# Hybrid decoder block on 8 cores: packed constants, two groups of x up front, u of S5 in column tiles, modulation spread into the heads

## The chip, the cores and the metric

The kernel runs on all 8 cores of one Trainium2 chip. Each core works on its own: core r takes batch r // 2 and one half of its 2048 tokens, so it owns 1024 tokens. The metric is the device time of the slowest core in microseconds; the median of three runs of the kernel before is 2160.23 us.

## The reference, cut to what matters

One layer, D = 2048, 4 batches of 2048 tokens, feed-forward width 5632. c gives six vectors of 2048 (shift, scale and gate for each half of the layer).

```
mod = silu(c) @ w_ada + b_ada;  sh1, sc1, g1, sh2, sc2, g2 = split(mod, 6)
h = rms_norm(x, norm1_w) * (1 + sc1) + sh1
q, k, v, g, u = split(h @ w_in)                  # 4 x 1024 and u: 1024
ret = group_norm(retention(rotary(q), rotary(k), v)); ret_out = silu(g) * ret   # 4 heads of 256
ssm = Re(C . scan(lam_bar, B_bar u)) + D u       # S5: 64 groups of 16 channels, 64 states each
ssm_g = gelu(ssm); ssm_out = ssm_g * sigmoid(ssm_g @ w_glu + b_glu)
x = x + g1 * (concat(ret_out, ssm_out) @ w_out)
h = rms_norm(x, norm2_w) * (1 + sc2) + sh2
x = x + g2 * ((silu(gate) * up) @ w_down);  out = rms_norm(x, final_norm_w)
```

Retention and the scan carry state over the tokens. A core with the second half of a sequence needs the state after the first half, so every core also computes h of the first 1024 tokens, and k, v and u of them; a mask (pmask) makes them zero on cores that own the first half.

## The kernel before

Everything is held transposed: features on partitions, tokens along the free dimension. h1p (prefix tokens) and h1m (own tokens) are bf16 tiles of 128 x 16 x 1024; x comes in four groups of 512 tokens (0 and 1 prefix, 2 and 3 own), each as four quarters of 1 MB. The weights lie in DRAM as float32 and are cast on the way into a ring of five slots of 1 MB, loaded from POOL's queue (pool_load, L465); a load into a slot waits until the block before it in that slot has been used. SP's queue loads x and the constants (sp_program, L398). The five engines run hand-written programs joined by semaphores; TensorE takes its work in the order of the list UNITS (L138), and a unit's PSUM bank is its place in that list modulo 8, so a unit also waits until the one eight places earlier has been emptied.

The stages, in order:

- Start. Unit ("ada", seg) multiplies silu(c), repeated to 32 columns, by eight blocks of w_ada; the four column tiles of 32 take 512 output features each (L654). Two segments, scale and shift of the first half, come here: ada 1, then the row sum of group 0 of x (tot1, L675), its broadcast (bc1, L680), then ada 0. VectorE computes S5's small constants in 31 dependent steps (prep, L1390).
- Prefix state. kv_units (L29): for each head h, kp and vp (k and v of the prefix, 128 tokens x 256 features per product, L690) and st, the state from them (L699). The order mixes heads 0 and 1 so that work on group 0 runs while group 1 of x is loaded and normalised. A group's x is squared on ScalarE (L905), added up on VectorE (L1139), and scaled and shifted by both into h1 (L1221, L917); groups 1 to 3 share one buffer, xb1, so each load waits for the scaling of the group before.
- S5. s5_units (L37): eight groups cc of 128 channels. u of a group is 4 products over 16 feature chunks (L708), each for 512 tokens. The scan works on blocks of 8 tokens: ScalarE writes u from PSUM into uM with the 8 positions of a block apart (u_out, L974), SP stores uM to DRAM (us, L430) and loads it back four times, 32 partitions each, into uR, where 4 of the 8 positions stand on the partitions (L436). Then sre and sim (L739) multiply uR by LBT; VectorE rotates the result by cs and sn (L1279 to L1286), scans it (L1293) and rotates back (L1307) with POOL's sums (L529, L531, L541). y adds two parts: inside the block, a block-diagonal matrix BD for each distance (bd, L726, masked on VectorE, L1268) times uM (L751), and the carried state, CLX times sbf (L757). VectorE adds D u in PSUM (skip, L1325), ScalarE takes the gelu (L1005). For the next group VectorE makes CLX (clx, L1230) and the argument of the tables (fgen, L1257), ScalarE the tables cs and sn (L991) and LBT (L985), the latter from a TensorE transpose (L719) of POOL's XE (L502). The other four segments of the modulation are computed here: two ap units a group (L666), each with two blocks of w_ada.
- Heads. head_units (L50), for each of four heads: q, k (L765), v and g (L774), the scores inside and across chunks (pd L784, po L794), the output o (L808 to L811), and the transpose (pe_tr, L818) of the gated, normalised result into mixT.
- Back. GLU (L839), where VectorE writes mixS = ssmg * sigmoid (L1454) in token order from data in block order; the output projection (L853), gate and up (L862), down (L871), norms and the output.

## Time and profile before

| | |
|---|---|
| median of 3 runs | 2160.23 us (lowest 2153.26) |
| the profiled execution | 2157.78 us, span of its slowest core 2156.5 us, all cores 2133.1 to 2156.5 |
| busy in the span | TensorE 1702.5 us (79%), VectorE 744.8 (35%), ScalarE 467.8 (22%), POOL 402.8 (19%) |
| granted TensorE clock, mean by core | 0.911 to 0.918 |
| mean rate of the DMA engines | 107 GB/s |
| the chain that ended last, by engine | TensorE 69%, DMA 13%, VectorE 6%, SP's queue 5%, issue 3% |

The span runs from the first to the last instruction of the slowest core, and shares refer to it. The chain is followed back from the last instruction to what released each step. A matmul row of the groups has the duration of one alone, though they are pipelined: their pace is read from the starts in a timeline. The idle time in brackets is that of the engine before the instruction, with what ended it.

### The profile page before, as it was taken

What the parts mean: (1) busy time and instruction counts of PE and PEld (TensorE: products, weight loads), DVE (VectorE), ACT (ScalarE), POOL (GpSimd) and SP (SyncE); (2) the same over time, 40 slices, a digit from 0 to 9 for tenths busy, and PEclk for the clock granted to TensorE, in tenths of its full rate; (3) what the DMA queues carried; (4) which work ended last, traced back from release to release, by engine and by line L of the source; (5) the groups of instructions that cost most, each with busy time, mean ns of one, the idle gap of its engine ahead of it and who ended that gap; (6) DMA issues with size and microseconds to landing.
All of it is one profiled execution on the core that took longest, in us unless ns stands there. A gap on an engine that the chain in (4) does not pass through costs nothing.

```text
span 2156.5 us, 25650 instructions; the slowest of 8 cores (2133.1 to 2156.5 us)
## 1 busy us (share of the span) xinstructions
PE 1702.5 (79%) x9800; PEld 896.7 (42%) x9800; DVE 744.8 (35%) x1075; ACT 467.8 (22%) x626; POOL 402.8 (19%) x468
## 2 busy tenths in 40 slices
PE   0014878545454579999889899999999999999995
PEld 0003666222222237776534344444444444444442
DVE  1043556666666652223645411011111111001245
ACT  1012445234333302322323300000000000001231
POOL 1000113555555532123100000000000000000112
PEclk9976889677767689999989999999999999999998
DMA  9957354366556564432698353443445444433886
GB/s 188 186 85 159 98 127 84 82 114 122 103 122 125 102 153 89 91 79 40 168 179 148 73 98 71 84 72 55 72 71 105 78 78 78 77 67 69 153 152 186
DMA packets 50342, 230.99 MB, mean 107 GB/s; under 512 B 6960, under 2 KB 15920, under 8 KB 30768
## 3 DMA queue, kind: packets, MB, share of 16 engines
q0 software_dynamic: 27792, 179.35, 47.2%
q1 hardware_dynamic: 22432, 50.01, 7.4%
q8 instruction: 81, 1.33, 0.2%
q14 instruction: 37, 0.30, 0.0%
HBM read 396.10 MB, written 12.58 MB: 190 GB/s over the span
## 4 chain that ended last, share of the span: by engine, by line
PE 69%; DMA 13%; DVE 6%; SPq 5%; issue 3%; ACT 2%; POOL 2%; DVEq 0%; ACTq 0%; POOLq 0%
PE psum L862 28%; PE psum L871 14%; PE psum L853 5%; PE psum L774 5%; PE psum L765 5%; PE psum L708 4%; DMA uR<-us 4%; PE psum L690 3%; DMA us<-uM 3%; DMA xb<-xT 3%; SPq L406 2%; DMA ring<-w_u 1%; SPq L408 1%; DMA ring<-w_ada 1%; DVE mixS L1454 1%
## 5 line engine op out<-in xcount | busy, mean ns | idle before, releaser
L862 PE MATMUL psum<-h,ring 128*128 128x512 bf16 x2816 | 610.6, 380 | 9.3 <-ACT sgb L1102 9.3
L862 PEld LDWEIGHTS psum<-h,ring 128*128 128x128 bf16 x2816 | 275.8, 98 | 343.6 <-issue 13.0
L871 PE MATMUL psum<-act,ring 128*128 128x512 bf16 x1408 | 304.5, 379 | 2.1 <-DVE act L1514 2.1
L1514 DVE TENSOR_TENSOR act<-psum,sgb 128x512 bf16<-128x512 f32 x88 | 60.8, 691 | 532.2 <-PE psum L862 529.0
L871 PEld LDWEIGHTS psum<-act,ring 128*128 128x128 bf16 x1408 | 137.5, 98 | 168.9 <-issue 3.6
L1102 ACT ACTIVATE sgb<-psum 128x512 bf16<-128x512 f32 x88 | 52.4, 597 | 688.1 <-PE psum L862 687.6
L1458 DVE SCALAR_TENSOR_TENSOR x<-psum,g,x 128x512 f32<-128x512 f32 x96 | 72.0, 750 | 289.6 <-PE psum L871 229.4
L690 PE MATMUL psum<-ring,h1p 128*128 128x256 bf16 x1024 | 122.6, 285 | 8.0 <-DMA ring<-w_in 6.0
L474 POOL DMA_DIRECT2D ring<-w_gu x44 | 23.2, 528 | 541.6 <-PE psum L862 449.0
L765 PE MATMUL psum<-h1m,ring 128*128 128x512 bf16 x512 | 113.8, 385 | 10.4 <-DMA ring<-w_in 10.4
L739 PE MATMUL psum<-uR,LBT 128*128 128x256 bf16 x128 | 28.1, 413 | 117.9 <-DMA uR<-us 106.3
L690 PEld LDWEIGHTS psum<-ring,h1p 128*128 128x128 bf16 x1024 | 104.7, 102 | 27.3 <-issue 11.4
L774 PE MATMUL psum<-ring,h1m 128*128 128x256 bf16 x1024 | 113.1, 273 | 0.0
L774 PEld LDWEIGHTS psum<-ring,h1m 128*128 128x128 bf16 x1024 | 99.8, 98 | 11.7
L474 POOL DMA_DIRECT2D ring<-w_dn x48 | 25.3, 528 | 349.6 <-PE psum L871 216.7
L654 PE MATMUL psum<-ring,crep 128*32 128x512 bf16 x128 | 15.4, 602 | 84.7 <-DMA ring<-w_ada 66.3
L765 PEld LDWEIGHTS psum<-h1m,ring 128*128 128x128 bf16 x512 | 50.4, 99 | 72.2 <-issue 14.4
L853 PE MATMUL psum<-mixS,ring 128*128 128x512 bf16 x256 | 61.8, 385 | 17.0 <-DVE mixS L1454 17.0
L1071 ACT ACTIVATE sqr<-x 128x512 f32<-128x512 f32 x60 | 37.8, 630 | 170.0 <-DVE x L1458 170.0
L708 PE MATMUL psum<-h1p,ring 128*128 128x512 bf16 x256 | 66.6, 421 | 9.6 <-DMA ring<-w_u 9.6
L739 PEld LDWEIGHTS psum<-uR,LBT 128*128 128x128 bf16 x128 | 17.8, 144 | 131.6 <-issue 124.5
L981 ACT ACTIVATE uM<-psum,pmask_sb 128x512 bf16<-128x512 f32 x16 | 40.5, 2565 | 141.9 <-PE psum L708 141.9
(209 smaller groups left out, 1862.8 us busy)
## 6 DMA issues: line engine op xcount, KB each, us to landing
ring<-w_ada POOLq DMA_DIRECT2D x48, 1024.0 KB, 14.0
ring<-w_gu POOLq DMA_DIRECT2D x44, 1024.0 KB, 8.2
ring<-w_dn POOLq DMA_DIRECT2D x48, 704.0 KB, 7.3
ring<-w_in POOLq DMA_DIRECT2D x24, 1024.0 KB, 14.0
xb<-xT SPq DMA_DIRECT2D x16, 1024.0 KB, 16.0
ring<-w_out POOLq DMA_DIRECT2D x16, 1024.0 KB, 9.5
x<-xmT SPq DMA_DIRECT2D x4, 2048.0 KB, 16.7
out<-x SPq DMA_DIRECT2D x32, 256.0 KB, 4.0
```

Source lines behind the costliest of these rows:

```text
L474: e.dma_start(out=ring_view(t, block), in_=block_of(d, block)).then_inc(s.ring[i % NRING], 16)
L690: ins = e.matmul(p[:, 256 * u:256 * u + 256], t.h1p[:, kc, c], w[:, kc, :], start=(kc == 0), stop=(kc == 15))
L708: ins = e.matmul(p, w[:, kc, :], h1_of(t, g)[:, kc, :], start=(kc == 0), stop=(kc == 15))
L739: ins = e.matmul(p[:, 256 * k:256 * k + 256], t.LBT[r][:, q, he, :], t.uR[:, q, 1 - he, :], start=(he == 0), stop=(he == 1))
L765: ins = e.matmul(p, w[:, kc, 128 * half:128 * half + 128], t.h1m[:, kc, tok(g)], start=(kc == 0), stop=(kc == 15))
L774: ins = e.matmul(p[:, 256 * u:256 * u + 256], t.h1m[:, kc, c], w[:, kc, :], start=(kc == 0), stop=(kc == 15))
L853: ins = e.matmul(p, w[:, ft % 2, fc, :], src, start=(n == 0), stop=(n == 15))
L862: ins = e.matmul(p, w[:, int(kind == "up"), kc, :], t.h2[:, kc, tok(g)], start=(kc == 0), stop=(kc == 15))
L871: ins = e.matmul(p, w[:, k, :], t.act[:, k, tok(g)], start=(k == 0), stop=(k == 21))
L1102: e.activation(t.sgb[k % 2][:], p, AF.Silu).then_inc(free_of(s, unit), 1)
L1458: e.scalar_tensor_tensor(t.x1[:, k, tok(g)], p, gate[:, k:k + 1], t.x1[:, k, tok(g)], op0=ALU.mult, op1=ALU.add).then_inc(free_of(s, unit), 1)
L1514: e.tensor_tensor(t.act[:, f % 22, tok(g)], p, t.sgb[k % 2][:], op=ALU.mult).then_inc(free_of(s, ("up", f, g)), 1)
```

## The change

- Constants: the separate small loads become four tensors, cpack, spack, qpack and ptab; identb is made by a ScalarE copy. SP loads cpack, group 0 of x, spack, group 1 of x, qpack, ptab, with no wait.
- Groups 0 and 1 both have a buffer of their own, are normalised before the prefix (pre1), and the prefix units run head by head: kp x4, vp x4, st. TensorE's first units are tot1 0, bc1 0, ada 1, tot1 1, bc1 1, ada 0. Groups 2 and 3 follow during the prefix, in buffer xb1.
- u of S5: a unit is now (cc, q), 32 of the 128 channels and all 2048 tokens that the half blocks need. Four column tiles e4 of 32 take the same weights and read h1 in steps of 8 tokens, each at another position in the block, so that PSUM already has uR's layout. ScalarE copies it to one of two uR buffers. uM, the store to DRAM and the reload are gone.
- BD becomes TW, made in column tiles (tw, 64 matmuls of 32 columns) with D on its diagonal (dmat), and y multiplies TW by uR in 48 matmuls of 128 columns. bd's mask and skip are gone.
- One ap unit a group stays in S5 (ap 0 to 7); ap 8 to 15 stand in the heads, after po and after g of each head.
- The own tokens are in block order from the transposes on: tr is four matmuls a unit that write PSUM with a step, in four units a head; mixS, x and out are contiguous in that order, and the host permutes the tokens of x and out.
- The ring: w_u takes halves of slot 4 during S5, the w_ada blocks of ap the other four; POOL issues each load as soon as its slot's unit stands ahead in the order.

```diff
 # order
+    for h in range(4):
+        u += [(w, h, q) for w in ("kp", "vp") for q in range(4)] + [("st", h)]
...
-        u += fill[0] + [("ap", 2 * cc)] + fill[1] + fill[2] + [("ap", 2 * cc + 1)] + fill[3] + [("y", cc, 0), ("y", cc, 1)]
+        u += fill[0] + fill[1] + [("ap", cc)] + fill[2] + fill[3] + [("y", cc, 0), ("y", cc, 1)]
...
-FRONT = [("ada", 1), ("tot1", 0), ("bc1", 0), ("ada", 0)] + kv_units() + s5_units() + head_units()
+FRONT = [("tot1", 0), ("bc1", 0), ("ada", 1), ("tot1", 1), ("bc1", 1), ("ada", 0)] + kv_units() + s5_units() + head_units()
 # sp_program
+    e.dma_start(out=t.cpack[:], in_=d.cpack[:]).then_inc(s.d_c, 16)
+    for g in range(4):
+        for q in range(4):
+            if g > 1:
+                if g == 2:
+                    e.wait_ge(s.h1a, 8 + 2 * q + 2)
+                    e.wait_ge(s.h1d, 8 + 2 * q + 2)
+                elif q < 3:
+                    e.wait_ge(s.scl, 4 * q + 4)
+                else:
+                    freed_wait(e, s, ("bc1", 2))
+            x = t.xb0 if g == 0 else t.xb1
+            e.dma_start(out=x[:, 4 * q:4 * q + 4, :], in_=d.xT[g, :, 4 * q:4 * q + 4, :]).then_inc(s.d_x[4 * (g % 2) + q], 16)
+        if g == 0:
+            e.dma_start(out=t.spack[:], in_=d.spack[:]).then_inc(s.d_s5, 16)
+        elif g == 1:
+            e.dma_start(out=t.qpack[:], in_=d.qpack[:]).then_inc(s.d_s5, 16)
+            e.dma_start(out=t.ptab[:], in_=d.ptab[:]).then_inc(s.d_tab, 16)
...
-        e.dma_start(out=d.us[cc % 2].rearrange("f q x -> q f x"), in_=t.uM[cc % 2][:].rearrange("p a b -> p (a b)")).then_inc(s.d_us, 16)
-        for e4 in range(4):
-            e.dma_start(out=t.uR[32 * e4:32 * e4 + 32, :, :, :].rearrange("p q h c -> p (q h) c"), in_=src[:, :, 3 - e4, :]).then_inc(s.d_ur, 16)
 # pe_program, u
-                ins = e.matmul(p, w[:, kc, :], h1_of(t, g)[:, kc, :], start=(kc == 0), stop=(kc == 15))
+                x = t.h1[:, :, kc, :].rearrange("p a (c h j) -> p h a c j", h=2, j=4)
+                for e4 in range(4):
+                    ins = e.matmul(p[32 * e4:32 * e4 + 32, :], w[:, kc, 32 * q:32 * q + 32], x[:, :, :, :, 3 - e4], start=(kc == 0), stop=(kc == 15))
 # tw instead of bd
-                ins = e.matmul(p, flat(t.X0[r][:]), t.CLX[cc % 2][r][:, 4 * b:4 * b + 4].rearrange("p e q a b -> p (e q a b)"), start=(r == 0), stop=(r == 1))
+            for k in range(2 if b < 2 else 4):
+                q, n, w = (2 * b + k, 8, 256) if b < 2 else (k, 4, 128)
+                for r in range(2):
+                    for e4 in range(4):
+                        ins = e.matmul(p[32 * e4:32 * e4 + 32, w * k:w * k + w], t.X0[r][:, q].rearrange("p a b -> p (a b)"),
+                                       t.CLX[cc % 2][r][:, e4:e4 + n, q].rearrange("p e a b -> p e (a b)"), start=(r == 0), stop=(r == 1))
 # y
-                        e.matmul(p[:, (i0 - 4 * b2) * 128:512], t.BD[:, dd, :], t.uM[cc % 2][:, i0 - dd:i0 - dd + n, 128:256], start=(dd == 0), stop=False)
+                                e.matmul(p[32 * q:32 * q + 32, o], t.TW[:, at:at + 32], t.uR[cc % 2][:, q, 256 * h + 128:256 * h + 256], start=(i == 4 * b2 and h == 0), stop=False)
 # pe_tr
-    for i in range(8):
-        ins = e.transpose(ptb[:, 128 * i:128 * i + 128], t.rtok[:, i, 128 * dc:128 * dc + 128], t.identb[:])
+    o = p.rearrange("p (i c) -> p c i", i=8)
+    for k in range(4):
+        ins = e.matmul(o[:, 16 * k:16 * k + 16, :], t.rtok[:, 4 * half + k, 128 * dc:128 * dc + 128], t.identb[:], start=True, stop=True)
 # act_program: u_out; the prefix order
+        p = full_wait(e, t, s, unit).rearrange("p (h a c) -> p a h c", h=2, a=2)
+        e.activation(o[:, 0], p[:, 0], AF.Copy, scale=t.pmask[:, 0:1]).then_inc(s.ys, 1)
+        e.copy(o[:, 1], p[:, 1]).then_inc(free_of(s, unit), 1)
...
+    v_prefix(0, 0)
+    squares(2, 0, 8); v_prefix(0, 1); squares(2, 8, 16); v_prefix(0, 2); v_prefix(0, 3); state(0)
 # dve_program: the start, the S5 loop
-    prep(e, t, s)
-    ada_out(0)
     mean1(0)
     diag1(0)
+    for k in range(16):
+        add1(1, k)
+    pre1(0)
+    prep(e, t, s)
+    ada_out(0)
+    mean1(1)
+    diag1(1)
+    pre1(1)
...
         scan(cc, 1); rotated(cc, 1)
-        ap(2 * cc)
         if cc < 7:
             clx(cc + 1); fgen(cc + 1)
-        ap(2 * cc + 1)
-        skip(cc, 0); skip(cc, 1)
-            bd(cc + 1, 0); bd(cc + 1, 1)
+            ap(cc)
+            dmat(cc + 1)
+            for b in range(3):
+                tw(cc + 1, b)
 # dve_back
-        o = t.mixS[:, co, :].rearrange("p (c i) -> p i c", i=8)[:, 4 * g:4 * g + 4, :]
-        e.tensor_tensor(o, a, b, op=ALU.mult).then_inc(s.ms, 1)
+        e.tensor_tensor(t.mixS[:, co, tok(g)], t.ssmg[:, co, tok(g)], t.sgm[i % 2][:], op=ALU.mult).then_inc(s.ms, 1)
```

## Rows read from the trace of the kernel before

**Rows 1.** Windows by stage: us, busy of each engine (instructions), granted clock, DMA share, GB/s
```profile
0.00:165.40 165.40, 19.21 (x139) 5.50 (x139) 37.93 (x80) 21.83 (x34) 14.18 (x31) 0.92 0.83 154
165.40:353.60 188.20, 138.88 (x1118) 117.21 (x1119) 97.72 (x157) 77.64 (x136) 36.15 (x46) 0.83 0.49 115
353.60:392.90 39.30, 15.77 (x87) 7.49 (x86) 11.10 (x12) 16.11 (x11) 6.58 (x8) 0.77 0.55 107
392.90:757.00 364.10, 191.32 (x1457) 93.28 (x1458) 242.55 (x295) 129.37 (x90) 192.49 (x175) 0.72 0.57 112
...
789.80:1041.60 251.80, 251.80 (x1896) 179.84 (x1897) 68.56 (x148) 61.80 (x107) 58.51 (x66) 0.99 0.41 78
1041.60:1088.70 47.10, 28.93 (x148) 13.53 (x146) 43.72 (x36) 16.25 (x22) 9.71 (x13) 0.85 0.95 249
...
1202.30:2156.50 954.20, 920.58 (x4255) 417.11 (x4252) 167.97 (x232) 111.48 (x176) 61.04 (x98) 0.98 0.48 90
```

**Rows 2.** Timeline of TensorE in the start: start us, us, instruction, idle before it
```profile
34.87 1.04 PE L654 MATMUL psum<-ring,crep 128*32 128x512 bf16 x8 [8.70 <-DMA ring<-w_ada]
...
66.25 1.05 PE L654 MATMUL psum<-ring,crep 128*32 128x512 bf16 x8 [5.52 <-DMA ring<-w_ada]
...
104.74 1.84 PE L675 MATMUL psum<-onef,acc 128*128 128x1 f32 x8 [31.55 <-DMA vinv_sb<-vinv]
130.43 2.05 PE L680 MATMUL psum<-dg,onef 128*128 128x512 f32 x2 [23.85 <-DVE dg L1151]
...
158.30 1.04 PE L654 MATMUL psum<-ring,crep 128*32 128x512 bf16 x8 [5.84 <-DMA ring<-w_ada]
```

**Rows 3.** Timeline of SP's queue in the start
```profile
10.08 6.31 SPq L406 DMA_DIRECT2D rnw_sb<-rnw  x1
...
40.61 20.47 SPq L406 DMA_DIRECT2D vinv_sb<-vinv  x1
```

**Rows 4.** Timeline of ScalarE: squares of the second group of x
```profile
193.75 1.15 ACT L905 ACTIVATE sq<-xb 128x512 f32<-128x512 f32 x2 [7.76 <-DMA xb<-xT]
...
203.26 1.15 ACT L905 ACTIVATE sq<-xb 128x512 f32<-128x512 f32 x2 [6.50 <-DMA xb<-xT]
```

**Rows 5.** Timeline of TensorE in the prefix
```profile
278.72 24.62 PE L690 MATMUL psum<-ring,h1p 128*128 128x256 bf16 x224
315.30 3.57 PE L699 MATMUL psum<-vtok,ktok 128*128 128x256 bf16 x16 [11.96 <-ACT vtok L946]
```

**Rows 6.** Timeline of TensorE in an S5 period
```profile
601.53 3.57 PE L739 MATMUL psum<-uR,LBT 128*128 128x256 bf16 x16 [14.38 <-DMA uR<-us]
...
610.28 3.63 PE L708 MATMUL psum<-h1p,ring 128*128 128x512 bf16 x16
...
617.30 1.05 PE L666 MATMUL psum<-ring,crep 128*32 128x512 bf16 x16
...
644.71 3.30 PE L739 MATMUL psum<-uR,LBT 128*128 128x256 bf16 x16 [4.76 <-ACT LBT L989]
```

**Rows 7.** Groups by line: out<-in, shapes, count, busy us, mean ns, idle before
```profile
L1514 DVE TENSOR_TENSOR act<-psum,sgb 128x512 bf16<-128x512 f32 x88 | 60.8, 691 | 532.2 <-PE psum L862 529.0 <-ACT sgb L1102 3.2
...
L981 ACT ACTIVATE uM<-psum,pmask_sb 128x512 bf16<-128x512 f32 x16 | 40.5, 2565 | 141.9 <-PE psum L708 141.9
...
L1454 DVE TENSOR_TENSOR mixS<-ssmg,sgm 128x512 bf16<-128x512 bf16 x16 | 37.1, 2674 | 0.0
```

**Rows 8.** Timelines of VectorE, ScalarE and POOL in the same S5 period
```profile
603.63 0.69 DVE L1279 TENSOR_TENSOR w<-psum,cs 128x512 f32<-128x512 f32 x1 [11.75 <-PE psum L739]
...
633.48 2.10 DVE L1263 SCALAR_TENSOR_TENSOR fr<-fr,fm 128x1024 f32<-128x1024 f32 x1
...
642.52 1.94 ACT L989 COPY LBT<-psum 128x1024 bf16<-128x1024 bf16 x2
...
635.71 1.26 POOL L523 TENSOR_TENSOR XE<-pb,pb 64x512 bf16<-64x512 f32 x1
```

**Rows 9.** Timeline of TensorE at the start of the output projection
```profile
1088.70 3.17 PE L853 MATMUL psum<-mixS,ring 128*128 128x512 bf16 x8 [17.00 <-DVE mixS L1454]
```

More of the change, by code:

```diff
@@ L349, in ring_view @@
 def ring_view(t, block):
-    r = t.ring[SLOT_OF[block][0]]
+    n = RING_SLOT[block]
+    r = t.ring[min(n, 4)]
     kind = block[0]
@@ L610, in rotate3, with pool_back @@
     e.tensor_tensor(o[:, 1, tok(g)], t.rt[2][:], t.rt[3][:], op=ALU.add).then_inc(s.rota, 1)
-def pool_back(nc, d, t, s):
+def pool_back(nc, d, t, s, blocks):
     e = nc.gpsimd
-    for block in back_blocks()[NRING - 1:]:
+    for block in blocks:
         pool_load(e, d, t, s, block)
@@ L679, in pe_program @@
             p, full = open_bank(unit)
[L680 removed]
+            e.matmul(p, t.onef, t.dg1[:].rearrange("p a b -> p (a b)"), start=True, stop=True).then_inc(full, 1)
         elif kind in ("kp", "vp"):
```

564 lines of the change are left out of this document (272 added, 292 removed).

## The prediction

> **What bounds the kernel now.** I read the stages first, then what each waits for. The table of stretches [rows 1] cuts the 2156.5 us of the slowest core into: the start, before the first product of the prefix (165.4 us); the prefix state (188.2); the way into the S5 groups (39.3); seven S5 periods (364.1, 52.0 each); four retention heads (251.8, TensorE busy throughout); the GLU (47.1, of which TensorE works 28.9); and the back (954.2, TensorE 920.6). The back and the heads are bound by TensorE. The change doesn't touch the back's matmuls; everything it can gain lies in the first 790 us and in the GLU.
>
> In the start the DMA engines are the full resource (share 0.83 [rows 1]). One 2 MB block of w_ada comes some 9.7 us after the other while quarters of x come beside it, and 6.6 us after it once they are in [rows 2]. So a block costs about 6.3 us and a quarter of x (1 MB) 3 us. Then TensorE stands before the first row sum until a constant has landed (104.74), and before the broadcast behind it until 130.43; the ring is full, three of sixteen blocks are still to come, and the last is used at 158.30 [rows 2]. The constants are late because from its 13th load on SP's queue takes 5 to 20 us for most of the small ones [rows 3]. In the prefix each next group of x is awaited: its quarters land about 10 us apart while weights load beside them [rows 4], and the state product of one head waits 11.96 us; between, 224 matmuls take 24.62 us, 0.110 each [rows 5]. In S5 the first product of a period waits for the reload of u (14.38 us) or, where that came early, for LBT (4.76), and then the period was 644.71 - 601.53 = 43.2 us [rows 6].
>
> **The change part by part.**
>
> Start. 26 small loads on SP become four (0.4, 0.85, 0.6 and 1 MB), and the four quarters of the second group are loaded before the last two. With the eight quarters these are 12 issues, as many as SP put out before its first long one [rows 3]. POOL loses the load of identb, ScalarE gets a copy (under 1 us). The bytes ahead of the last w_ada block: 16 x 6.3 = 101, eight quarters 24, constants 2.9 MB at 3 = 9, and some 6 for the first issue: 140 us. TensorE now waits for the first row sum and broadcast before it uses any w_ada block. That stops the ring from about 50 to 60 us, but SP's quarters fill the engines then. The second group's row sum stands on VectorE behind 16 products of 128x512 (about 10 us by [rows 7]) and the 31 small steps of S5's constants (some 16 of the 37.9 us that VectorE works in this stretch [rows 1]), until about 106 us; its broadcast is ready at 110, when five blocks are still in flight, so nothing is lost. Then the transpose, the modulation and the first weights: first product at 147 instead of 165.4, **18 us less**.
>
> Prefix. 1024 matmuls x 0.110 = 112.6; four states, about 9 with their cold starts; first microseconds at the low clock 2. The third group of x can only be issued when the second has been used, from 149 us on, against four weight blocks in flight: at 9.3 us a pair its last quarter lands near 184 [as in rows 4]. Head 0 is through at 175; v's and k's last quarters stand behind the squares of that quarter on ScalarE and VectorE, so the first state is ready at 191: 16 us stall. The next two states wait about 5 and 2 us behind the shifts. 147 us in all instead of 188.2: **41 less**. This ends at 294.
>
> u. This is the open price. Before: 64 matmuls of 128x512, 16 in about 3.5 us [rows 6], 14 us a group. Now 256, each 32 columns wide, four beside each other, each reading h1 in steps of eight bf16 (16 bytes). For four such tiles with contiguous operands there is a row: 16 in 1.05 us [rows 6], 0.98 without the lap with what follows, 0.061 each; 256 are 15.7 us. That is the low end (below it nothing, it is TensorE's full rate). No row shows TensorE reading in steps. The nearest by step is VectorE's write of mixS, also in 16-byte steps, 2674 ns against 691 for a contiguous 128x512 [rows 7], 3.9 times; ScalarE's uM, in 512-byte steps, takes 2565. That gives 60.5 us as the high end. One row is nearest in engine and direction, the other in step; I take the value between them in ratio, twice: 31.3 us. The Trainium skill, page "SBUF — State Buffer", section "Door 1: The DMA port swizzle", says that SBUF has lines of 16 bytes, that full speed needs two hits in a line, and that each crossing pays. By that rule every element of the new operand pays, and the low end is out; mixS agrees as a write, and no row here shows a read.
>
> Into S5. Removed are the store and the reload of u. u of group 0 starts at 294; ScalarE's emptying is now contiguous, two halves of some 0.4 us instead of 2565 ns [rows 7], then LBT 1.9 [rows 8]: the first S5 product at 294 + 31.3 + 0.8 + 1.9 = 328, 34 instead of 39.3 us: **5 less**. VectorE's and POOL's preparation (memsets a third longer, CLX, tables, XE) is through by 306.
>
> S5 period. With the DMA gone, the next chain ends: products start on VectorE at 603.63 and its tables' argument is done at 635.6; ScalarE then makes the tables, the gelu, and LBT, ending at 644.46 [rows 8]; the next product follows. That is the 43.2 of [rows 6]. Of it one addition (0.6) moves behind. POOL's XE ends at 636.97 [rows 8], 1.3 us after VectorE, and ScalarE's tables cover it. The new VectorE work (diagonal 0.7, two casts 0.8, three additions 1.5) comes while ScalarE makes tables, gelu and LBT, 8.8 us; two masks and two D-terms (2.7) leave. The 64 small TW matmuls and the 48 of y (32 columns wide, 128 or 256 long: 2 to 3 us by the 0.061 for 512) stand where four of bd and 24 of y stood, inside the 43 us in which TensorE works 27 [rows 1]. Of four w_ada blocks a period two remain. u at 31.3 ends, counted from the first S5 product, at 1.8 + 31.3 + 1 (ap) = 34; its emptying stands before the tables on ScalarE: 34.7 + 8.8 + 0.3 = 43.8, with a cold start 44.5. Seven periods 311.5 instead of 364.1: **52.5 less**. POOL's loads between its two sums now wait for the ap in the middle of u, about 2 us, which the same 8.8 us cover. The last group has no u and stays at 32.8.
>
> Heads. Eight ap units (16 matmuls of 0.061, 0.98 each) come out of cover into a stretch with TensorE full [rows 1]: 7.8 us. Their 16 blocks make eight blocks of 6.3 us a head, 50 of 66 us, against a DMA share of 0.41 now, and each has a ring turn of five blocks; I cost them at nothing; if POOL, which issues them between rotations, is late, a head loses some 6 us. VectorE has them in idle time. The transposes of a head, 16 of 128 columns, 0.9 us at half the 0.110 of 256 columns, now write PSUM in steps; between 0 and three times more (the factor 3.9), I take 1 each: 4. **12 more.**
> The Trainium skill, page "PSUM — Partial Sum Buffer", section "Specifications (TRN2)", says that any non-contiguous pattern slows matmuls significantly; the sum by its rule is nearer the high end, 11 us, and no row shows it.
>
> GLU. 16 writes of mixS, each holding back the next but one, hold up the output projection until 1088.70, idle 17.00 [rows 9]. Contiguous they take about 0.69 [rows 7], below TensorE's 28.9 / 16 = 1.8 a unit [rows 1], so TensorE's 28.9 and one transpose decide. The load of x and w_out has 17 us less room; I give back 1: **16 less.**
>
> Sum: -18 -41 -5 -52.5 +12 -16 = -120.5. The profiled execution took 2157.8 (span 2156.5), the median is 2160.2, which I keep as the base: 2040 us.
>
> **The rivals.**
> *u as fast as contiguous* (15.7). For it: four column tiles already read four different operands at full rate [rows 6]. Then the first S5 product comes 15.6 us earlier and the period is VectorE's and ScalarE's 42.5: 7 x 2 = 14 more. 2010 us.
> *u at the price of mixS's step.* TensorE becomes the bound of S5. Period 1.8 + 60.5 + 1 + 0.6 + 8.8 + 0.3 = 73: seven cost 511 instead of 364, +147; the entry 63, +24; with -18 -41 +12 -16 this is +108: 2268 us, slower. It decides from a u of 47 us a group (three times) on: 8 u is what every period and the entry carry, and there gain and loss are equal. For it: [rows 7], 3.9 times with the very step. Against: those are writes of single 2-byte elements by other engines. By the Trainium skill's rule on lines, above, this direction is right and its size open.
> *u about three times* (42 to 52 us): within 2% of before, 2117 to 2203.
> *The front doesn't deliver*: the five weight blocks and the third group of x collide as before [rows 4], and the new order, which gives a head's states no other group to work on, turns the stall of 16 into 40 or more; two thirds of the 59 us are lost: 2079.
> That the change doesn't do what it says: the store and reload are deleted, so at least that wait must go.
>
> **How the numbers follow.** Twice, hidden: 0.38. Contiguous speed: 0.25. Poor front: 0.09. These three are faster by over 2% (about what a measurement can tell from no change): 0.72. Three times: 0.10, the same. 3.9 times: 0.18, slower. The range reaches from the clean case less 15 us (front stalls absent), 1995, to 2175, which takes in most of the threefold case and leaves the 3.9 case out. The likeliest case alone is 2015 to 2065.
>
> **What would show it.** The first prefix product near 147, its end near 294; 256 u matmuls a group in about 31 us (16: contiguous; 60: mixS's price); S5 periods of 44 with ScalarE's LBT as the last wait, or, if I am wrong, TensorE busy with u and VectorE waiting for it; heads of 68 to 69 us each; the output projection starting 30 us after the GLU. I am wrong first of all if u's matmul takes over 180 ns.

## The result and the profile of the changed kernel

The changed kernel takes 2275.19 us (median of four runs, 2273.72 to 2275.98) against 2155.41 for the kernel before beside it (2153.26 to 2160.23). The ratio, with its 95% interval, is 1.0525 (1.0489 to 1.0561): the change is slower by 5%. In some executions of any kernel one die, sometimes both, shows a lower granted clock and the time is some per cent longer; all medians, ranges and ratios from here on leave these out. I had forecast 2040 us in a range of 1995 to 2175: the forecast was wrong in sign, and the time fell near the second rival, 2268 us. The profiled execution took 2273.7 us, its slowest core's span 2272.7.

The table of stretches of the changed kernel, in the columns of [rows 1]:

```profile
0.00:152.80 152.80, 21.31 (x149) 7.99 (x149) 59.07 (x114) 31.84 (x52) 13.63 (x29) 0.71 0.96 192
152.80:314.10 161.30, 132.56 (x1112) 113.33 (x1116) 83.15 (x137) 63.83 (x113) 31.70 (x43) 0.90 0.56 124
314.10:374.90 60.80, 60.31 (x338) 12.21 (x338) 8.01 (x9) 9.90 (x15) 12.10 (x11) 1.00 0.08 16
374.90:876.80 501.90, 462.52 (x3372) 108.48 (x3373) 192.68 (x299) 79.58 (x118) 145.68 (x159) 0.98 0.20 39
876.80:906.40 29.60, 17.30 (x197) 8.46 (x196) 21.57 (x37) 1.09 (x2) 16.24 (x17) 0.85 0.29 50
906.40:1169.60 263.20, 263.19 (x2024) 184.92 (x2025) 75.89 (x160) 62.80 (x113) 67.31 (x83) 0.99 0.76 137
1169.60:1200.00 30.40, 29.79 (x148) 14.29 (x147) 18.23 (x36) 15.55 (x23) 7.92 (x12) 1.00 1.01 234
1200.00:1320.00 120.00, 116.09 (x533) 52.64 (x532) 53.29 (x81) 33.59 (x52) 8.44 (x16) 0.99 1.02 190
```

Against [rows 1]: the start -12.6 us, the prefix -26.9, the way into S5 +21.5, the seven periods +137.8, the last S5 group -3.2, the heads +11.4, the GLU -16.7, and the output projection with its norm +4.5 (from its first matmul to that of the next stage 117.9 instead of 113.5). The sum is +115.8; the spans differ by 116.2. Everything that the change was made to shorten is shorter except the place where u is made, and there the loss (159.3 us) is more than twice all the gains (59.4).

What fills it is one line. In the page's groups of instructions (line, engine, operation, shapes, count, busy us, mean ns, idle before) and in TensorE's timeline of the second S5 period:

```profile
L713 PE MATMUL psum<-h,ring 128*32 128x512 bf16 x2048 | 464.0, 1079 | 0.0
```
```profile
443.93 3.37 PE L749 MATMUL psum<-uR,LBT 128*128 128x256 bf16 x16 [4.45 <-ACT LBT L1004]
447.23 28.98 PE L713 MATMUL psum<-h,ring 128*32 128x512 bf16 x128
476.01 1.07 PE L669 MATMUL psum<-ring,crep 128*32 128x512 bf16 x16
476.89 28.98 PE L713 MATMUL psum<-h,ring 128*32 128x512 bf16 x128
505.67 0.87 PE L763 MATMUL psum<-uR,TW 128*32 128x128 bf16 x48
...
515.74 3.30 PE L749 MATMUL psum<-uR,LBT 128*128 128x256 bf16 x16 [5.80 <-ACT LBT L1004]
```

u's 128 matmuls take 28.98 us, 0.226 each; the ap unit between them, in the same tiles but with a contiguous moving operand, takes 1.07 us for 16 (1.05 in [rows 6]). A single u matmul lasts 1079 ns. This period is 71.8 us (the seven average 71.7), of which TensorE works 66. The wait named ahead of the next product, LBT, is only the tail: ScalarE had waited for u (464.9 us over the eight groups), so its tables, gelu and LBT start when u ends.

### The profile page after: what moved, and what is told of

Same layout as the page of the kernel before. It is cut to its first block, busy times and chain, and to the rows that moved or that the text cites. A ratio compares the mean times of both kernels' runs of the same rounds, so it can differ in the third digit from the quotient of the medians.

```text
span 2272.7 us, 30232 instructions; the slowest of 8 cores (2259.3 to 2272.7 us)
## 1 busy us (share of the span) xinstructions
PE 2022.1 (89%) x12104; PEld 918.8 (40%) x12104; DVE 678.2 (30%) x1099; ACT 409.1 (18%) x660; POOL 363.6 (16%) x466
## 4 chain that ended last, share of the span: by engine, by line
PE 82%; DMA 6%; ACT 4%; DVE 4%; issue 2%; another core or an unknown queue 1%; POOL 0%; DVEq 0%; ACTq 0%; SPq 0%; POOLq 0%
PE psum L875 27%; PE psum L713 20%; PE psum L884 13%; PE psum L786 5%; PE psum L777 4%; PE psum L866 4%; PE psum L693 3%; DMA xb<-xT 3%; DMA ring<-w_out 1%; PE psum L749 1%; DVE acc L1155 1%; DMA ring<-w_ada 1%; PE psum L852 1%; ACT LBT L1004 1%
## 5 line engine op out<-in xcount | busy, mean ns | idle before, releaser
L875 PE MATMUL psum<-h,ring 128*128 128x512 bf16 x2816 | 611.2, 381 | 9.3 <-ACT sgb L1118 9.3
L713 PE MATMUL psum<-h,ring 128*32 128x512 bf16 x2048 | 464.0, 1079 | 0.0
L875 PEld LDWEIGHTS psum<-h,ring 128*128 128x128 bf16 x2816 | 276.1, 98 | 343.9 <-issue 13.8
L713 PEld LDWEIGHTS psum<-h,ring 128*32 128x32 bf16 x2048 | 70.8, 115 | 369.1 <-issue 367.9
L1548 DVE TENSOR_TENSOR act<-psum,sgb 128x512 bf16<-128x512 f32 x88 | 60.8, 692 | 532.8 <-PE psum L875 529.6
L777 PE MATMUL psum<-h,ring 128*128 128x512 bf16 x512 | 113.8, 385 | 12.3 <-DMA ring<-w_in 12.3
L693 PE MATMUL psum<-ring,h 128*128 128x256 bf16 x1024 | 118.5, 280 | 4.9 <-DMA ring<-w_in 4.9
L786 PE MATMUL psum<-ring,h 128*128 128x256 bf16 x1024 | 113.3, 273 | 0.0
L693 PEld LDWEIGHTS psum<-ring,h 128*128 128x128 bf16 x1024 | 103.0, 101 | 21.3 <-issue 6.9
L786 PEld LDWEIGHTS psum<-ring,h 128*128 128x128 bf16 x1024 | 100.0, 98 | 13.4 <-issue 1.7
L997 ACT ACTIVATE uR<-psum,cpack_sb 128x256 bf16<-128x256 f32 x32 | 15.2, 474 | 464.9 <-PE psum L713 464.9
L777 PEld LDWEIGHTS psum<-h,ring 128*128 128x128 bf16 x512 | 50.5, 99 | 73.7 <-issue 15.9
L500 POOL DMA_DIRECT2D ring<-w_ada x48 | 25.9, 543 | 298.3 <-PE psum L669 114.2
L1307 DVE TENSOR_TENSOR fr<-qpack_sb,cpack_sb 128x512 f32<-128x512 f32 x8 | 6.3, 794 | 203.8 <-ACT cs L1015 203.6
L1155 DVE TENSOR_TENSOR acc<-acc,sq 128x512 f32<-128x512 f32 x60 | 42.9, 716 | 76.7 <-ACT sq L918 71.9
```

The costliest lines, as they stand in the source:

```text
L500: e.dma_start(out=ring_view(t, block), in_=block_of(d, block)).then_inc(s.ring[RING_SLOT[block]], 16)
L693: ins = e.matmul(p[:, 256 * u:256 * u + 256], t.h1p[:, kc, c], w[:, kc, :], start=(kc == 0), stop=(kc == 15))
L713: ins = e.matmul(p[32 * e4:32 * e4 + 32, :], w[:, kc, 32 * q:32 * q + 32], x[:, :, :, :, 3 - e4], start=(kc == 0), stop=(kc == 15))
L777: ins = e.matmul(p, w[:, kc, 128 * half:128 * half + 128], t.h1m[:, kc, tok(g)], start=(kc == 0), stop=(kc == 15))
L786: ins = e.matmul(p[:, 256 * u:256 * u + 256], t.h1m[:, kc, c], w[:, kc, :], start=(kc == 0), stop=(kc == 15))
L875: ins = e.matmul(p, w[:, int(kind == "up"), kc, :], t.h2[:, kc, tok(g)], start=(kc == 0), stop=(kc == 15))
```

## The experiments

My theory after the result was that the reading step of u's moving operand is the whole loss (STEP in the texts below). Its rivals: the four column tiles, which read the same 16-byte pieces at the same moment, get in each other's way (SHARED); column tiling with 512 columns is slow by itself; or the new order of the units is. I call four matmuls that run beside each other in the four column tiles a foursome.

**Read patterns, one in each group of S5.** Only group 0 makes u, so the output is not the reference's.

The groups are: 1 contiguous; 2 and 3 steps of 2 and 4 elements; 4 a step of 8 with all four tiles at the same addresses; 5 a step of 8 with each tile in another kc; 6 a step of 16; 7 a step of 8 in one matmul of 128 columns.

```diff
+                    if cc == 1:
+                        rhs = t.h1[:, e4 // 2, kc, tok(e4 % 2)]
+                    elif cc == 2:
+                        rhs = step(2, kc)[:, e4 % 2, e4 // 2]
+                    elif cc == 3:
+                        rhs = step(4, kc)[:, e4]
+                    elif cc == 4:
+                        rhs = x[:, :, :, :, 3]
...
+                    elif cc == 7:
+                        o, lhs = p, w[:, kc, :]
```

> The changed kernel with u's moving operand read in another pattern in each of its eight groups; the sums that it makes are not u (group 0 is as before), so the output is not the reference's. Two theories of why a foursome of u (four column tiles, 32 columns each, 512 columns moving) takes 0.90 us instead of 0.25: STEP, each matmul pays for its own read in steps of 16 bytes; SHARED, the four tiles, which start 2 bytes apart in the same 16-byte pieces, get in each other's way. Expected per foursome. Group 1, contiguous: both 0.25. Group 2, step of 2 elements (4 bytes): STEP between 0.25 and 0.5, SHARED 0.25 (different pieces). Group 3, step of 4 elements: STEP 0.45, SHARED 0.9. Group 4, step of 8, all four tiles at the same addresses: both 0.9 (if equal addresses are merged in SHARED, 0.25). Group 5, step of 8, the four tiles in different kc chunks: STEP 0.9, SHARED 0.25. Group 6, step of 16 elements: STEP 0.9 (a piece for each element, as with 8) or 1.8 (if the price goes with distance), SHARED 0.9. Group 7, one matmul of 128 columns (no column tiles) with the step of 8, in place of four: STEP 0.9 if one read pays as four do, SHARED 0.22 to 0.25. Total time: four groups cheaper under STEP (1, 2, 3 in part), some 2275 - 42 - 30 - 25 = 2180; under SHARED also groups 5 and 7, 2100.

TensorE's timeline, the first half of groups 1 to 7 in this order:

```profile
376.30 7.09 PE L731 MATMUL psum<-h,ring 128*32 128x512 bf16 x128
416.11 7.43 PE L731 MATMUL psum<-h,ring 128*32 128x512 bf16 x128
459.07 14.66 PE L731 MATMUL psum<-h,ring 128*32 128x512 bf16 x128
502.49 29.24 PE L731 MATMUL psum<-h,ring 128*32 128x512 bf16 x128
574.48 28.98 PE L731 MATMUL psum<-h,ring 128*32 128x512 bf16 x128
646.13 29.54 PE L731 MATMUL psum<-h,ring 128*32 128x512 bf16 x128
719.18 28.98 PE L731 MATMUL psum<-h,ring 128*128 128x512 bf16 x32
```

Divided by 32 foursomes: 0.222 contiguous, 0.232 in steps of 2, 0.458 in steps of 4, 0.914 and 0.906 in steps of 8, whether the tiles share addresses or lie far apart, 0.923 in steps of 16. And 32 matmuls of the full 128 columns with the step of 8 take the same 28.98 us, 0.906 each. So tiles don't collide (the rival's 0.25 for groups 5 and 7 is out), tiling is not slow (0.222 is four matmuls of 512 columns in the time of one), and distance hardly counts. Of the theory STEP one value missed, on the cheap side: steps of 2 were put at 0.25 to 0.5. The kernel took 2186.2 us in one run; 2180 was expected.

**How many tiles, and how long a run.** Only group 0 makes u here too.

Groups 1, 2 and 3 have one, two and three tiles with the step of 8. Groups 4 to 7 have four tiles that read runs of 16, 4, 2 and 8 elements, one run in each four times its length.

```diff
-                for e4 in range(4):
...
+                for e4 in range({1: 1, 2: 2, 3: 3}.get(cc, 4)):
...
+                    if cc in (4, 5, 6):
+                        r = {4: 16, 5: 4, 6: 2}[cc]
+                        rhs = t.h1[:, :, kc, :].rearrange("p a (c j r) -> p j a c r", j=4, r=r)[:, 3 - e4]
+                    elif cc == 7:
+                        rhs = t.h1[:, :, kc, :].rearrange("p a (c j r) -> p j a c r", j=4, r=8)[:, 3 - e4]
```

> The changed kernel with the number of column tiles or the length of the runs changed in each of u's groups; only group 0 makes u itself, so the output is not the reference's. Theories STEP (each matmul pays for its own steps) and SHARED (four reads of the same 16-byte pieces collide), and a third, SUM: one read port serves all column tiles, and each 16-byte piece touched costs one turn of it. Per step of kc. Groups 1, 2, 3: one, two, three tiles with the step of 8 elements. STEP: 0.9 for any number. SHARED: 0.22, then rising. SUM: 0.225, 0.45, 0.68 (with group 0: 0.90), that is 0.225 for each tile. Group 4, runs of 16 contiguous elements (32 bytes), next run 128 bytes on, four tiles: all three near 0.25, at most 0.3. Group 5, runs of 4 (8 bytes) of each 32 bytes: STEP 0.3 to 0.45, SUM 0.25 if two elements of a piece are enough, 0.45 if a piece costs one turn for 4 elements where 8 would be free. Group 6, runs of 2 (4 bytes) of each 16 bytes: STEP 0.45, SUM 0.45, SHARED 0.9. Group 7, runs of 8 (16 bytes) of each 64 bytes: all 0.25 to 0.3. The total time, under SUM, is some 2275 - 42 - 28 - 14 - 42 - 42 - 28 - 42 = about 2060, with each period no shorter than VectorE and ScalarE allow (some 42.5 us).

The long stretch of the first half of groups 1, 2 and 3 (30 steps of kc), then of group 4, the second half of group 5, the first of 6, and the second of 7:

```profile
374.87 27.17 PE L721 MATMUL psum<-h,ring 128*32 128x512 bf16 x30
446.18 27.17 PE L721 MATMUL psum<-h,ring 128*32 128x512 bf16 x60
518.06 27.17 PE L721 MATMUL psum<-h,ring 128*32 128x512 bf16 x90
589.88 7.09 PE L721 MATMUL psum<-h,ring 128*32 128x512 bf16 x128
641.15 7.51 PE L721 MATMUL psum<-h,ring 128*32 128x512 bf16 x128
673.80 14.80 PE L721 MATMUL psum<-h,ring 128*32 128x512 bf16 x128
726.13 7.08 PE L721 MATMUL psum<-h,ring 128*32 128x512 bf16 x128
```

One, two or three tiles take the same 27.17 us for 30 steps, 0.906 a step: a single stream of steps pays in full, and others run beside it for nothing. The theory SUM (one port, 0.225 a tile, which gives 0.90 for four as well) falls, and with it its 2060 us: the kernel took 2156.7, since the groups with fewer tiles kept their full price. Runs of 16, 8 and 4 elements cost 0.222, 0.221 and 0.235 (for runs of 4 STEP had 0.3 to 0.45, too much); runs of 2 cost 0.463, as much as steps of 4. Both have two elements in each 16-byte piece.

**More patterns, among them writes to PSUM.**

Group 1 reads in steps of 3, group 2 runs of 4 in each 8 elements, group 3 the same 6 elements further on. Group 4 reads the weights in steps; groups 5, 6 and 7 write PSUM in steps of 8, in steps of 2, and in runs of 16, with a contiguous moving operand.

```diff
+                    elif cc == 4:
+                        lhs = w[:, kc, :].rearrange("p (c s) -> p s c", s=4)[:, q, :]
+                    elif cc in (5, 6):
+                        o = o.rearrange("p (c i) -> p i c", i=2 if cc == 6 else 8)
+                        rhs = rhs.rearrange("p (i c) -> p i c", i=2 if cc == 6 else 8)
+                    elif cc == 7:
+                        o = o.rearrange("p (c i r) -> p i c r", i=4, r=16)
+                        rhs = rhs.rearrange("p (i c r) -> p i c r", i=4, r=16)
```

> The changed kernel with other patterns in u's groups (only group 0 makes u, so the output is not the reference's), to find the rule behind the price. So far, per foursome of 512 columns: contiguous 0.222, steps of 2, 4, 8, 16 elements 0.232, 0.459, 0.905, 0.92; runs of 2 in each 8 elements 0.463, the same for one tile, two, three or four, and for one matmul of 128 columns. Theory PIECE: what costs is a new 16-byte piece, and 4 elements of bf16 taken from it one after the other pay for it. Rival JUMP: what costs is how far the next element lies, or how many jumps a run has. Group 1, step of 3 elements (2.7 in a piece): PIECE 0.22 x 4 / 2.67 = 0.33; JUMP 0.3 to 0.45. Group 2, runs of 4 at the start of each 8 elements (4 in each piece): PIECE 0.222 to 0.235; JUMP above 0.25. Group 3, the same runs moved by 6 elements, so that each lies across two pieces (2 and 2): PIECE 0.46; JUMP as group 2. Group 4, the moving operand contiguous, the weights' 32 columns in steps of 4 elements: 0.22 if the load of weights stays hidden, up to 0.25 if not. Groups 5 to 7, moving contiguous, the output written to PSUM with neighbours 8, 2, and (runs of 16) 64 elements apart: the heads' transposes took 1.91 us for 16 of 128 columns with a step of 8, and 0.97 in runs of 16, so group 5 about 0.44, group 7 0.222, group 6 either 0.22 (the price is like the read's, by pieces) or 0.44 (any step pays twice).

The second half of groups 1 to 7:

```profile
390.25 11.22 PE L729 MATMUL psum<-h,ring 128*32 128x512 bf16 x128
426.62 7.48 PE L729 MATMUL psum<-h,ring 128*32 128x512 bf16 x128
469.64 7.61 PE L729 MATMUL psum<-h,ring 128*32 128x512 bf16 x128
510.46 7.08 PE L729 MATMUL psum<-h,ring 128*32 128x512 bf16 x128
558.75 13.90 PE L729 MATMUL psum<-h,ring 128*32 128x512 bf16 x128
602.01 13.90 PE L729 MATMUL psum<-h,ring 128*32 128x512 bf16 x128
637.43 7.08 PE L729 MATMUL psum<-h,ring 128*32 128x512 bf16 x128
```

The step of 3 costs 0.351 (0.33 expected), runs of 4 in a piece 0.234. Group 3 gave 0.238 where I had written 0.46, and the error was in my working, not in the rule: elements 6, 7, 8, 9, then 14, 15, 16, 17 take 8, 9, 14 and 15 one after the other from one piece, so it too has four. This group doesn't tell the theories apart. Weights read in steps cost nothing that is seen (0.221). A write to PSUM in steps costs 0.434, half the rate, and the same for a step of 2 as of 8; in runs of 16 it costs nothing. All reads fit one rule to within 8%: a new 16-byte piece takes as long as four bf16 elements at full speed, so four elements taken from it one after the other pay for it. The rule is fitted to these patterns; why it is four was not tested.

**The change with contiguous reads in the wrong layout** (u's tokens in another order, so not the reference's output).

```diff
-                    ins = e.matmul(p[32 * e4:32 * e4 + 32, :], w[:, kc, 32 * q:32 * q + 32], x[:, :, :, :, 3 - e4], start=(kc == 0), stop=(kc == 15))
+                    ins = e.matmul(p[32 * e4:32 * e4 + 32, :], w[:, kc, 32 * q:32 * q + 32], t.h1[:, e4 // 2, kc, tok(e4 % 2)], start=(kc == 0), stop=(kc == 15))
```

> The changed kernel with all of u's matmuls reading 512 contiguous elements (four column tiles, four different runs of 512); everything else is the change's. u's tokens are then in another order, so the output is not the reference's. It tells what the change gives if its reads cost nothing extra. Theory (the step of the read is the whole loss): a foursome takes 0.25, a group of u 16 us instead of 57.8; the way into S5 falls from 60.8 to 19 us, a period from 71.7 to the 42.5 that VectorE and ScalarE need: 2275 - 42 - 7 x 29.2 = 2029 us, a ratio of 0.94 to the kernel before. Rival (column tiling itself, or the order of the units, is the loss): a foursome stays over 0.5 us and the time over 2150.

2019.13 us, ratio 0.9347 (0.9295 to 0.9399); a group of u takes 14.0 us. The read of one operand is worth 256 us, 1.8 times the 140 us that the rest of the change gives against the kernel before beside it (2159.32). Column tiling and the order of the units, which this kernel keeps, are not to blame. It is 10 us faster than expected, 8 of it because a period takes 41.4 us where I had 42.5; and u's low end, which I had set at 0.061 a matmul (from 16 with their tail), is 0.055 in a long row.

**v1: the whole computation, without the price.** Inside each chunk of 128 tokens, place 16 j + c of h1 holds token 8 c + j. The host lays out x, the rotary tables, the decays and the mask so; retention doesn't mind, since its chunk is 128 tokens. u's tiles then read runs of 16.

```diff
+SPOT = np.arange(NT).reshape(8, 16, 8).transpose(0, 2, 1).reshape(NT)
...
-                x = t.h1[:, :, kc, :].rearrange("p a (c h j) -> p h a c j", h=2, j=4)
+                x = t.h1[:, :, kc, :].rearrange("p a (n j c) -> p a n j c", j=4, c=16)
...
-        ins = e.matmul(o[:, 16 * k:16 * k + 16, :], t.rtok[:, 4 * half + k, 128 * dc:128 * dc + 128], t.identb[:], start=True, stop=True)
+        ins = e.matmul(o[:, :, 16 * k:16 * k + 16], t.rtok[:, 4 * half + k, 128 * dc:128 * dc + 128], t.identb[:], start=True, stop=True)
```

> A version that computes the reference: tokens are stored in h1 in another order inside each chunk of 128 (place 16 j + c holds token 8 c + j; the tables, decays, mask and x are laid out so by the host), so that u's four column tiles read runs of 16 elements (32 bytes, next run 128 bytes on) instead of single elements 16 bytes apart, and the transposes of a head write PSUM in runs of 16 instead of steps of 8. Theory (the piece of 16 bytes, not the jump, costs): u 16 to 17 us a group, period 42.5 to 43.5, transposes back to 0.97 for 16 (4 us less in all): 2275 - 42 - 7 x 29 - 4 = 2026 us, ratio 0.94 to the kernel before. Rival (any access that is not one run pays, at every jump): u above 30 us a group, period above 50, over 2070 us.

2016.90 us, ratio 0.9335 (0.9283 to 0.9387), where 2026 was expected. It beats both kernels. Its stretches from the start to the end of the seven periods, and TensorE's rows around the fourth product:

```profile
0.00:151.30 151.30, 21.06 (x149) 8.04 (x149) 59.91 (x116) 32.71 (x53) 13.63 (x29) 0.70 0.96 194
151.30:311.60 160.30, 132.71 (x1108) 113.32 (x1108) 82.12 (x135) 62.97 (x111) 31.57 (x43) 0.90 0.56 124
311.60:328.70 17.10, 16.62 (x338) 9.99 (x337) 7.93 (x10) 9.58 (x15) 12.08 (x11) 1.00 0.34 64
328.70:618.50 289.80, 171.81 (x3361) 100.41 (x3362) 233.08 (x298) 79.66 (x118) 185.38 (x159) 0.77 0.38 67
```
```profile
451.59 2.79 PE L749 MATMUL psum<-uR,LBT 128*128 128x256 bf16 x16 [2.46 <-ACT LBT L1004]
...
492.80 3.03 PE L749 MATMUL psum<-uR,LBT 128*128 128x256 bf16 x16 [2.56 <-ACT LBT L1004]
```

The period is 41.4 us, and now the last wait is what the forecast said it would be: VectorE's argument of the tables, then ScalarE's tables, gelu and LBT. GpSimd's XE, on the other way to LBT, ends only some 2 us before the tables do (at 486.4 and 488.3 in this period), and the chain that the profile follows back goes over it; which of the two a faster engine would have to shorten was not tested. TensorE has 17 us of each period to spare. The heads' transposes, 1.91 us for 16 in the changed kernel, take 1.06 here, and a head 68.3 us instead of 69.1.

**v2: the second group's mean and diagonal before S5's constants.**

```diff
+    root(1)
     e.wait_ge(s.d_s5, 32)
...
-    root(1)
...
+    mean1(1)
+    diag1(1)
     pre1(0)
     prep(e, t, s)
     ada_out(0)
-    mean1(1)
-    diag1(1)
     pre1(1)
```

> Version v1 with one move: VectorE makes the second prefix group's mean and diagonal, and ScalarE its root, before the products of the first group and the 31 small steps of S5's constants, not behind them. Of the start, I had forecast the first prefix product at 147; it came at 152.8, and TensorE's broadcast of group 1 waited 28.3 us for VectorE while every block of w_ada behind it had landed. Theory: the DMA engines, which move without a gap otherwise, had nothing for some 6 us (their share is 0.89 in the ten us before 120 and 0.50 in the ten after); with the broadcast at about 93 instead of 119 they never run dry, the first prefix product is at 146 to 147, and the time falls by 5 to 6 us to 2011. Rival: the last w_ada block comes no earlier, since the engines' total is what counts (no change, 2017), or VectorE's constants, now later by some us, push the modulation (the first product at 150 or later).

2017.39 us, ratio 0.9337 (0.9311 to 0.9363); 2011 was expected, and nothing of the gain is seen beside v1, which ran on another chip. The first prefix product is at 148.2 on the slowest core and at 149.4 at the latest on any (144 to 153 in the changed kernel), but the first S5 product comes at 329.1, against 328.7 in v1. Whether the prefix ate the gain or v1 would have been later on that chip, this run leaves open.

**v3: all modulation units back in S5.** Two units in each period, none in the heads; the ring's order goes with them.

```diff
-        u += fill[0] + fill[1] + [("ap", cc)] + fill[2] + fill[3] + [("y", cc, 0), ("y", cc, 1)]
+        u += fill[0] + fill[1] + [("ap", 2 * cc)] + fill[2] + fill[3] + [("ap", 2 * cc + 1), ("y", cc, 0), ("y", cc, 1)]
```

> Version v1 with the last part of the change undone: all 16 units of the modulation stand in S5 again, two in each of its eight periods, and none in the heads. Theory (in v1 TensorE is idle for 17 of 41 us in an S5 period, and full in the heads): the heads lose 8 x 1.0 = 8 us, two each; the S5 period stays at 41.3 us, since the second addition of 0.7 us on VectorE stands where it waits for ScalarE's tables: 2017 - 8 = 2009 us. Rival: the four w_ada blocks of a period (4 MB, and 0.5 MB of w_u) are too much for the DMA engines or come late to TensorE, since the ring can take them only when the ones before are used: the S5 period grows by 1 us or more, and the time stays at 2017 or over.

**v4: both.**

> Both edits together on v1 (the second group's row sum before the constants, and all modulation units in S5). They touch different stretches, so their gains should add: 2017 - 6 - 8 = 2003 us, a ratio of 0.927 to the kernel before. If the start's gain is eaten by the prefix (its weights come as before), it is 2008.

v3 took 2019.07 us (ratio 0.9335, 0.9301 to 0.9369) where 2009 was expected, v4 2010.62 (0.9304, 0.9283 to 0.9326) where 2003 was. v2, v3 and v4 ran on one chip: putting the modulation back gains 6.8 us from v2 to v4, and the earlier row sum 8.5 from v3 to v4. v3's own first product came at 158.2, later than v1's by 7 us with the same start, so v1 and v3 had to be measured on one chip.

**The four beside each other**, with **v5**: v4 with the weights of k and v of head 0 loaded before GpSimd's last S5 sums.

```diff
         if cc == 7:
-            pool_load(e, d, t, s, ("ap", 15, 1))
+            for block in (("ap", 15, 1), ("wk", 0), ("wv", 0)):
+                pool_load(e, d, t, s, block)
```

> Version v1 once more, on the same chip as the three that follow. v3, with v1's own start, had its first prefix product at 152 to 158 us on the eight cores where v1 on another chip had 147 to 154, so v1 and v3 can't be compared across the two. Theory (the chips differ by some 5 us at the start, where the DMA engines are full, and moving all modulation units into S5 gains 4 to 8 us): v1 is 4 to 8 us over v3 here. Rival (v3's way gains nothing): they are within 2 us.

> Version v3 (all modulation units in S5) beside v1 on one chip. In its trace the heads took 66.1 us each instead of 68.3 (8.6 less), the S5 periods 42.4 instead of 41.3 (7.7 more), and the stretch from the last S5 product to the first k was as long. By that the two parts cancel, to about 1 us; by the theory of 8 us gained, v3 is at v1 - 8.

> Version v4 (v3 and the second group's row sum before the constants). Its first prefix product was at 148.6 to 149.1 on all eight cores; v3's at 152 to 158 on the same chip. Theory: the earlier broadcast closes the gap of the DMA engines and all of it comes through: v3 - 6 to v3 - 8. Rival: the prefix eats it, as it did in v2, where head 0's state then waited for the third group of x: at most v3 - 3.

> Version v4 with the weight blocks of k and v of head 0 loaded by GpSimd before its sums of the last S5 period instead of behind its rotation of q (their places in the ring are free by then). In v4 TensorE waits 13.4 us for k's block (12.3 in the changed kernel, 11.9 in v1), which is issued at 647.9 and used at 659.1. Theory: issued near 629, it has landed when y is through at 645.5, and the wait goes: 13 us less, v4 - 13. Rival: the load waits on the DMA engines behind the last modulation block, or the wait moves to v's or q's block: half of it stays, v4 - 6 or less.

v1 2017.83 us (ratio 0.9338, 0.9321 to 0.9356), v3 2013.12 (0.9319, 0.9302 to 0.9336), v4 2007.48 (0.9290, 0.9274 to 0.9306), v5 1991.15 (0.9215, 0.9194 to 0.9237). The step from v1 to v3 is 4.7 us, in the 4 to 8 expected. The intervals of these two ratios overlap, and those of v3 and v4 just do, but the times themselves don't: v1 2016.3 to 2018.6, v3 2013.0 to 2014.0, v4 2004.9 to 2008.8. The parts of the step from v1 to v3, by the traces: heads 7.8 us less, S5 periods 6.8 more (42.3 against 41.3), the last S5 group 1.1 more, and the output projection 4.8 less, most of it a wait for a block of w_out that v3 doesn't have. v1's row:

```profile
967.34 3.31 PE L866 MATMUL psum<-mixS,ring 128*128 128x512 bf16 x8 [2.91 <-DMA ring<-w_out]
```

I had expected the parts in S5 and the heads only, and the S5 period was to stay as it was; it grew by 1 us, as the rival had it, so the two nearly cancel. The gain comes from a place whose matmuls the edit didn't touch. v4 is 5.6 us under v3: its first product is at 146.8 (145.9 to 147.7 on the eight cores) against 153.6 (149.5 to 153.6). Here the start's gain comes through, where v2 showed none over v1. v3 and v4 stood side by side on two chips and differ in that edit alone, so this is the better evidence; v2 beside v1 on one chip was not run, and whether the gain needs v3's order stays open. v5 gains 16.3 us more, 3 more than expected. The wait for k's block is gone (v4's row, then v5's):

```profile
657.64 15.84 PE L781 MATMUL psum<-h,ring 128*128 128x512 bf16 x64 [13.19 <-DMA ring<-w_in]
```
```profile
643.73 13.76 PE L782 MATMUL psum<-h,ring 128*128 128x512 bf16 x62 [0.16 <-issue]
```

## Why the prediction was wrong, point by point

**The step that failed is the price of u**, the term of 31.3 us a group. The working named both ends, 15.7 and 60.5, and said that 47 decides the sign; the runs show 58.0 (464.0 over eight groups), and a matmul every 226 ns, past the 180 that the forecast named as its first sign of being wrong. I took the value between the ends in ratio, because one row was near in engine and the other in step. The row near in step was right almost to the number: mixS pays 3.9 times for its 16-byte step by [rows 7] (3.6 against the same operation in the changed kernel, contiguous, at 748 ns), u 4.1 times (0.906 against 0.222). That a write of VectorE and a read of TensorE pay nearly the same was not known before; no run shows that they have one cause. The other row, the ap unit, had no step in it at all: it could say what a tile costs, nothing about a step. The experiment with the contiguous read shows that the sign turned on this term: with u at full speed the kernel takes 2019 us, and my rival for that case said 2010.

**That 2268 came so near is in part luck.** The forecast's own sum, with 58.0 for u, gives 2248, 27 us under the measured time. The start missed by 5, the prefix by 14, the periods by 1.2 each and the output projection by 4.5, with some 4 us back in other places; the rival's 60.5 for u, 2.5 too much in each of eight groups, hid 20 of the 27. In the same way the 9 us between 2010 and 2019 are what is left of larger misses that partly cancel: a slower start and prefix against shorter periods.

**The rule and the chances.** The Trainium skill, page "SBUF — State Buffer", section "Door 1: The DMA port swizzle", says that each crossing to a new 16-byte line pays and that two hits in a line are enough for full speed. The traces agree on the line, and on the price where an element stands alone in it (0.906); they don't agree on the two hits, for this operand: two elements to a line run at half speed (0.458), four at nearly full speed (0.232). I had written that by this rule the contiguous case is out, and still gave that case 0.25, more than the 0.18 of the 3.9-fold one, which came. The likeliest case got 0.38 with no row behind its factor of two.

**The way into S5 and the period** follow from it: 60.8 us instead of 34, and 71.7 instead of 44.5, where the rival had 63 and 73. In v1 the second way of the period, VectorE, tables, gelu, LBT, gives 41.4 against the 42.5 that I had.

**The start** was forecast at 147, and came at 152.8. TensorE's and the queue's rows show the step:

```profile
118.98 2.05 PE L683 MATMUL psum<-dg,cpack_sb 128*128 128x512 f32 x2 [28.30 <-DVE dg L1167]
...
146.89 1.04 PE L657 MATMUL psum<-ring,crep 128*32 128x512 bf16 x8 [5.98 <-DMA ring<-w_ada]
152.79 0.59 PE L693 MATMUL psum<-ring,h 128*128 128x256 bf16 x2 [4.85 <-DMA ring<-w_in]
```
```profile
122.56 0.53 POOL L500 DMA_DIRECT2D ring<-w_ada  x1 [35.26 <-PE psum L657]
```
```profile
84.82 1.15 ACT L918 ACTIVATE sq<-xb 128x512 f32<-128x512 f32 x2 [6.29 <-DMA xb<-xT]
...
88.61 9.65 DVE L1195 TENSOR_TENSOR xb<-xb,psum 128x512 f32<-128x512 f32 x16
98.17 0.19 DVE L1436 TENSOR_TENSOR ar<-spack_sb,dtt 128x32 f32<-128x32 f32 x1
```

I had the broadcast at 110 with five blocks in flight; it came at 119, and the five blocks had landed. The 16 products (9.65 us) and the constants (98.2 to 113.9) took what I had given them. What I had too early is their begin: they stand behind the squares of group 1, whose last quarter of x was awaited until 84.8, so VectorE began at 88.6, where my 106 for the end means 80. After the broadcast GpSimd could issue the next blocks only at 122.6, and the DMA engines had stood for some 6 us (share 0.89 and 0.50 in the ten us before and after 120). v4, with the row sum ahead of the products and the constants, has no such gap (shares of 1.01 and 1.02 there) and starts at 146.8; in its first run, on the other chip, it started at 148.6 to 149.1.

**The prefix** took 161.3 us, not 147, and saved 26.9 of the forecast 41. Its waits are 14.5, 5.4, 5.4, 2.1 and 1.3 us; I had 16, 5 and 2, so some 6 us more. The other 8 are TensorE's own: the two row sums and broadcasts inside the prefix (4.8 us) were left out of my sum, and the lower clock took more than I had given it (granted clock 0.90 in this stretch). A state product takes 3.57 us behind the waits of 14.5 and 5.4 us, and 1.91 behind those of 2.1 and 1.3.

**The heads** (69.1 us each, forecast 68 to 69) and **the GLU** (30.4 us to the first matmul of the output projection, forecast 30) were right. The output projection, which I gave 1 us, takes 4.5 more: 3.9 us of it is a wait for a block of w_out that the kernel before doesn't have, and v3, with the modulation back in S5, doesn't have it either. I had costed the spread modulation blocks at nothing for the DMA engines; in the heads' own time that held, though their share rose there from 0.41 to 0.76, and the bill came one stage later. The last S5 group I left at 32.8 without asking what bounds it: k of head 0 waits for its weights, 12.3 us here and already 10.4 in the kernel before. The group came 3.2 us shorter, and this wait, which stands in both kernels, was open to be taken away, as v5 does.

## What to carry to other kernels

When an unknown price lies between two rows, ask of each row whether it contains the property that is disputed; a row without it is no end to average with. Before a matmul reads a moving operand in steps, count how many elements in a row it takes from each 16 bytes: here four of bf16 were nearly free and one cost four times the time. A layout made on the host (runs of 16 instead of single elements) cost nothing in v1, because what stands between works on whole chunks. After a large cost is gone, look again at the waits that are left, those of the old kernel too: the early load of one head's weights was worth more here (16.3 us) than the two reorderings together (10.4). And when a forecast's total is near, put the measured price into its sum: here that showed 27 us of other misses.

## What the runs showed of the hardware

- TensorE's moving read of 512 columns of bf16: 0.222 us with more than four elements in a row from each 16-byte piece, 0.232 to 0.238 with exactly four, 0.351 in steps of 3, 0.46 with two, 0.906 with one, 0.923 in steps of 16. The price is that of each stream: one, two, three or four column tiles, and one matmul of 128 columns, all take 0.906. A lone stream pays in full, and four beside each other pay no more, at the slow rate as at the full one (0.222).
- Writes of fp32 to PSUM in steps of 2 or 8 elements halve the rate (0.434 against 0.222); runs of 16 don't. In the heads, 16 transposes of 128 columns take 1.91 us with steps of 8 and 1.06 with runs of 16. The Trainium skill, page "PSUM — Partial Sum Buffer", section "Specifications (TRN2)", names lines of 8 bytes and says that any non-contiguous pattern slows matmuls significantly. The steps agree with that, the runs of 16 do not.
- Weights of 32 columns read in steps of 4 elements cost nothing that is seen (0.221 against 0.222).
- A busy TensorE hides its own loss: in the changed kernel the share of busy time rose from 79% to 89% and the mean granted clock to 0.955 to 0.959, against 0.911 to 0.918 before, while the time rose by 5%.
